# Weighing the values of two heads: alternating matmuls in place of one head after the other

## The chip, the cores and the metric

The kernel runs on all 8 cores of one Trainium2 chip. The time of a run is the device time of the slowest core in microseconds (us). Each core computes 64 of the 512 tokens to the end; what concerns all tokens (keys, values, the recurrence) every core computes for itself, so the cores do not talk to each other, and each reads all weights.

## What is computed

One hybrid decoder block for 512 tokens of width 2048, in float32: two token mixers side by side (a gated linear recurrence with 8 heads, and an attention with 16 query heads on 4 key/value heads of width 64), merged by sigmoid gates, and then a SwiGLU layer of width 5632. The attention adds three parts with a gate each; with 512 tokens every block of keys is selected and the window covers all of them, so two of the parts are full causal attentions over different keys and values, and one attends to 31 compressed blocks:

```python
p_c = masked_softmax(s_c, end_pos[None, :] <= t[:, None])
o_cmp = jnp.einsum('bkgtn,bknd->btkgd', p_c.astype(v_cmp.dtype), v_cmp)
...
o_slc = jnp.einsum('bkgtn,bktnd->btkgd', p_s.astype(vg.dtype), vg)
...
o_win = jnp.einsum('bkgtn,bknd->btkgd', p_w.astype(vwc.dtype), vwc)

o = gc[..., 0:1] * o_cmp + gc[..., 1:2] * o_slc + gc[..., 2:3] * o_win
```

## The kernel before

The program is written by hand for each engine, with semaphores between them. What sets the order of the work is a stream of units of the weights (`STREAM`; a unit is 256 input rows by 512 columns of float32, 512 KB). SyncE loads unit after unit into a ring of slots, each when the unit before it in that slot has been used (`unit_done`). The ring has 8 slots at first; 23 more come in as the tokens' activations are no longer needed: 4 after the last score, 1 after the last values are weighed, and 2 with each unit of the round `I1`. ScalarE rounds a unit to a high part (`split_hi`, L1004), VectorE subtracts to get the low part (`split_lo`, L1341), both three units ahead of TensorE. The tokens' rounds (`C`, `F0`, `F1`, `K`, `V`, `I0`, `I1`) compute a block of 512 columns for all 512 tokens: 24 matmuls of 512 columns per unit. Between their units stand, in the rounds `I0` and `I1`, two units each of blocks that only the core's own 64 tokens need (4 matmuls each). What follows `I1` needs only own tokens: a little work per unit of weights.

On every engine a function `side` puts the attention's work between the units. The attention takes 16 steps `k`, two for each pair of heads `hp`: `b` = 0 are the selected keys and values, `b` = 1 those of the window. Two steps begin in each unit of `I0` and `I1`, one ahead of its first and one ahead of its second 12 matmuls. At position `k` TensorE issues, in this order: `weigh_values(k - 4)`, the transposes of the probabilities `turn_probs(k - 2)` (L547), and `score(k)`. VectorE takes the maximum (L1452), ScalarE the exponential (L1067), VectorE scales (L1462); ScalarE copies the transposed probabilities from PSUM bank 5 to one of two buffers `PT` (`take_probs`, L1091), for which the values of two steps before must have been weighed.

`weigh_values` (PSUM bank 7) is the place of the change. The two heads of a pair write the same 64 columns of the bank, head 0 on partitions 0 to 63 and head 1 on partitions 64 to 127. Each head has 4 matmuls, one for each 128 tokens of the past (`Vb` stationary, 64 columns; `PT` moving, 64 columns), and in even steps one more ahead of them, with the compressed values `VC` on 32 partitions. Before, head 0 has all of its matmuls, then head 1. The last matmul of head 1 signals `v_done`. Those who wait for `v_done` are ScalarE in `take_probs`, VectorE ahead of the copy of a finished pair out of bank 7 (`OBF`, L1628, every second step), and VectorE in `take_in` of `I1`. All matmuls are issued through a helper, so their line in the profile is L498; the tiles tell them apart. A float32 matmul leaves two records in the profile.

Of the kernel before, what the change touches and what calls it, by code (L numbers as in the profile page):

```python
# [32 lines left out]
OWN = T // CORES  # L33
# [6 lines left out]
NT = T // P  # L40
HEADS = 8
KV = 4
DH = 64
# [92 lines left out]
STEPS = 2 * PAIRS  # L136
# [17 lines left out]
def step_of(name, q, s):  # L154

    if name in ("I0", "I1"):
        return 16 * int(name[1]) + 2 * q + s
    return None


def hybrid_block(nc, w, x_t, x_own, w_gate, vecs, consts, mask, rope_k, pe, w2, b2, g_post, g_postf, out):
    with ExitStack() as ctx:
        def sem(name):
            return ctx.enter_context(nc.semaphore(name))
# [18 lines left out]
        def small(name, shape, dt=F32):  # L183
            size = int(np.prod(shape[1:])) * (2 if dt == BF16 else 4)
            t = nc.alloc_sbuf_tensor_at(name, shape, dt, offset=base + small_at[0])
            small_at[0] += -(-size // 32) * 32
            assert small_at[0] <= int(Z_AT * KB)
            return t
# [21 lines left out]
        VC = small("v_cmp", [NC, KV, DH])  # L210
# [14 lines left out]
        def z(name, shape, dt, kb):  # L225
            return at(name, shape, dt, Z_AT + kb)
# [56 lines left out]
        Vb = z("values", [P, NT, 2, KV, DH], F32, 52)  # L283
        PB = [z(f"probs{i}", [P, T], F32, 36 + 2 * i) for i in range(3)]
        PT = [z("probs_t0", [P, NT, P], F32, 42), z("probs_t1", [P, NT, P], F32, 60)]
        PC = z("probs_cmp", [P, PAIRS, NC], F32, 40)
        PCT = z("probs_cmp_t", [NC, PAIRS, P], F32, 72)
# [20 lines left out]
        ps = ctx.enter_context(nc.psum_tensor("ps", [P, 8, T], F32))  # L308
# [29 lines left out]
            "own_f_ready", "ln_done", "px_ready", "dec_done", "qk_ready", "lev_done", "att_taken", "eb_ready", "qe_ready"))  # L338
        krot_done, k_ready, ks_ready = sem("krot_done"), sem("k_ready"), sem("keys_parts_ready")
        cs_done, cmax_ready, cexp_done, pc_ready = (sem(n) for n in ("cs_done", "cmax_ready", "cexp_done", "pc_ready"))  # L340
        s_done, max_ready, exp_done, p_ready, v_done, o_ready, v_ready = (sem(n) for n in (
            "s_done", "max_ready", "exp_done", "p_ready", "v_done", "o_ready", "v_ready"))
        ob_hi, ob_lo, st_done, st_ready, it_ready, ro_done, osq_ready, omean_done, ostd_ready, oa_ready, oa_hi, oa_lo = (
            sem(n) for n in ("ob_hi_ready", "ob_lo_ready", "st_done", "st_ready", "it_ready", "ro_done", "osq_ready",
                             "omean_done", "ostd_ready", "oa_ready", "oa_hi_ready", "oa_lo_ready"))
# [47 lines left out]
        def flat(t):  # L393
            return t.rearrange("p a b -> p (a b)")
# [101 lines left out]
        def _(pe_):  # L496
            def mm(o, l, r, start, stop):
                return nc.tensor.matmul(o, l, r, start=start, stop=stop, skip_group_check=True)  # L498
# [53 lines left out]
            def weigh_values(k):  # L552
                hp, b = k // 2, k % 2
                kv = hp // 2

                pe_.wait_ge(turn_taken, prob_turn_no[k])
                if k == 0:
                    pe_.wait_ge(v_ready, 1)
                if b == 0:

                    pe_.wait_ge(o_ready, hp)
                for hh in range(2):
                    o = ps[DH * hh:DH * hh + DH, 7, 0:OWN]
                    cols = slice(OWN * hh, OWN * hh + OWN)
                    if b == 0:
                        mm(o, VC[:, kv, :], PCT[:, hp, cols], True, False)
                    for c in range(NT):
                        last_mm = mm(o, Vb[:, c, b, kv, :], PT[k % 2][:, c, cols], False, b == 1 and c == NT - 1)
                last_mm.then_inc(v_done, 1)

            def level(lev):
                if lev == 0:
# [50 lines left out]
            def side(name, q, s):  # L623
# [77 lines left out]
                if k is not None:  # L701
                    if 0 <= k - VALUE_LAG < STEPS:
                        weigh_values(k - VALUE_LAG)
                    if 0 <= k - TURN_LAG < STEPS:
                        turn_probs(k - TURN_LAG)
                        prob_turn_no[k - TURN_LAG] = turns[0]
                    if k < STEPS:
                        score(k)
# [202 lines left out]
            for u, (name, q) in enumerate(STREAM):  # L911
                if name in ROUND_NAMES:
                    all_tokens(u, name, q)
                elif name in OWN_BLOCKS:
                    n = OWN_BLOCKS.index(name)
# [14 lines left out]
                elif name in LATE:  # L930
                    n = LATE.index(name)
# [56 lines left out]
        def _(act):  # L988
# [29 lines left out]
            def turned():  # L1018
                turns[0] += 1
                act.wait_ge(turn_done, turns[0])  # L1020
# [65 lines left out]
            def take_probs(k):  # L1086
                turned()
                prob_turn[k] = turns[0]
                if k >= 2:
                    act.wait_ge(v_done, k - 1)  # L1090
                act_fn(flat(PT[k % 2][:]), ps[:, 5, :], ACT.Copy).then_inc(turn_taken, 1)  # L1091

# [34 lines left out]
            def side(name, q):  # L1127
# [74 lines left out]
                for s in range(2):  # L1202
                    if (name, q, s) in TURN_AT:
                        take_turn(TURN_AT[name, q, s])
                    k = step_of(name, q, s)
                    if k is not None:
                        if 0 <= k - TURN_LAG < STEPS:
                            take_probs(k - TURN_LAG)
                        if k < STEPS:
                            exponentiate(k)  # L1210
# [117 lines left out]
        def _(dve):  # L1328
# [23 lines left out]
            def wait_bank(name, c):  # L1352

                if c < 3:
                    dve.wait_ge(bank_done, 3 * ROUND_NAMES.index(name) + c + 1)
                else:
                    dve.wait_ge(unit_done, AT[name, 7] + 1)
# [92 lines left out]
            def maxima(k):  # L1450
                dve.wait_ge(s_done, k + 1)
                nc.vector.tensor_reduce(negmax[:, k % 4:k % 4 + 1], ps[:, 6, :], AX.X, MAX, negate=True).then_inc(max_ready, 1)  # L1452

            def weigh(k):
                hp, b = k // 2, k % 2
                r = slice(k % 4, k % 4 + 1)
                dve.wait_ge(exp_done, k + 1)
                dve.reciprocal(rsum[:, r], expsum[:, r])
                then()
                tt(rsum[:, r], rsum[:, r], gates[:, hp, 1 + b:2 + b], MUL)  # L1460
                then()
                ts(PB[k % 3][:], PB[k % 3][:], rsum[:, r], None, MUL).then_inc(p_ready, 1)  # L1462

            def take_in(half):
                if half:

                    dve.wait_ge(v_done, STEPS)
                for c in range(NT):
                    wait_bank(f"I{half}", c)
                    o = ts(IT[:, half, c, :], ps[:, c, :], rtm[:, c:c + 1], None, MUL)  # L1470
                    o.then_inc(pre_taken, 1)
                dve.wait_ge(pre_taken, 24 + 4 * half)
                dve.sem_inc(it_ready, 1)

            def side(name, q):
# [57 lines left out]
                if here == ("F1", 0):  # L1533
                    dve.wait_ge(crot_done, 1)
                    c, s = (con[0:DH, k:k + NC].unsqueeze(1).to_broadcast([DH, KV, NC]) for k in (K_CC, K_SC))
# [50 lines left out]
                if name == "V" and 1 <= q <= 4:  # L1586
                    kv = q - 1
# [30 lines left out]
                for s in range(2):  # L1618
                    k = step_of(name, q, s)
                    if k is not None:  # L1620
                        if k < STEPS:
                            maxima(k)
                        if 0 <= k - 1 < STEPS:
                            weigh(k - 1)
                        if 0 <= k - VALUE_LAG < STEPS and (k - VALUE_LAG) % 2:
                            hp = (k - VALUE_LAG) // 2
                            dve.wait_ge(v_done, 2 * hp + 2)
                            dve.tensor_copy(OBF[:, hp, :], ps[:, 7, 0:OWN]).then_inc(o_ready, 1)  # L1628
                if here in SPLIT_AT:
                    what = SPLIT_AT[here]  # L1630
                    if what == "q":
                        for half in range(2):
# [4 lines left out]
                            o = tt(QL[:, v, :], QT[:, v, :], QH[half][:].bitcast(F32), SUB)  # L1637
# [6 lines left out]
                if here in (("I0", 7), ("I1", 7)):  # L1644
                    take_in(int(name[1]))
# [103 lines left out]
            for u, (name, q) in enumerate(STREAM):  # L1749
                if not DIRECT[u]:  # L1750
                    split_lo(SPLIT_NO[u] + LEAD)
                side(name, q)
# [117 lines left out]
```

## Time and profile before

| | |
|---|---|
| median of 3 runs | 1041.52 us (1040.31 to 1057.74) |
| span of the profiled execution, slowest core (core 4) | 1046.8 us |
| spans of the 8 cores | 1023.0 to 1046.8 us |
| TensorE, matmuls busy | 983.1 us, 94% |
| TensorE, weight loads (beside the matmuls) | 732.8 us, 70% |
| VectorE, ScalarE, GpSimd busy | 724.7, 607.9, 42.8 us |
| moved by DMA | 275.30 MB, mean 263 GB/s |

The profile lists one execution. Busy times are sums of records and overlap: a matmul's record lasts from its start to its modelled end, while the next may have started, so what a series costs is read from where the records start. The page cuts the span into 40 slices of 26.2 us each; a digit is the busy share in tenths. PEclk is the clock granted to TensorE as a share of the full one. PE stands for matmuls and PEld for the loading of stationary operands, DVE for VectorE, ACT for ScalarE, SPq for SyncE's queue that issues the loads.

### The profile page before, as it was taken

To read this page: it belongs to the slowest core of one execution; us is meant where nothing else is said; L and a number is where in the kernel's file an instruction comes from. 1 tells how busy PE (TensorE), PEld (TensorE's weight loads), DVE (VectorE), ACT (ScalarE), POOL (GpSimd) and SP (SyncE) were. 2 spreads that over 40 slices of the span, in tenths; PEclk is the share of its full clock that TensorE was granted. 3 is DMA by queue.
4 is the path that set the end of the run, shared out by engine and by line. 5 is a ranking of instruction groups with operands and counts; after the bars stand their busy time and mean duration, and the time that the engine had idled before them with its cause. 6 is when DMAs were issued, how large, how long until landed. Compare 5 with 4: busy or idle time off the path is not lost.

```text
span 1046.8 us, 11982 instructions; the slowest of 8 cores (1023.0 to 1046.8 us)
## 1 busy us (share of the span) xinstructions
PE 983.1 (94%) x4417; PEld 732.8 (70%) x4425; DVE 724.7 (69%) x847; ACT 607.9 (58%) x743; POOL 42.8 (4%) x53
## 2 busy tenths in 40 slices
PE   8999999999999999999999999899999888878785
PEld 6888888888877867778888756565766556644442
DVE  5868546577878765454454988796898677766675
ACT  4745444565555554444445776786777666665564
POOL 5500000000000000000000000000000000000000
PEclk9888888999999999999998999998999898999999
DMA  8857556676668875337999999999999999999994
GB/s 268 265 152 218 164 169 181 188 220 197 181 201 242 264 215 146 120 121 255 317 330 330 332 324 340 321 335 330 325 337 323 340 329 332 334 329 336 322 340 147
DMA packets 77706, 275.30 MB, mean 263 GB/s; under 512 B 8896, under 2 KB 8944, under 8 KB 77584
## 3 DMA queue, kind: packets, MB, share of 16 engines
q1 hardware_dynamic: 75648, 270.18, 81.1%
q0 software_dynamic: 2000, 4.36, 1.7%
q8 instruction: 35, 0.57, 0.2%
q14 instruction: 23, 0.19, 0.1%
HBM read 270.84 MB, written 0.52 MB: 259 GB/s over the span
## 4 chain that ended last, share of the span: by engine, by line
PE 64%; DMA 21%; DVE 8%; ACT 4%; issue 2%; SPq 1%; DVEq 0%; ACTq 0%
PE ps L498 62%; DMA w_raw<-in_w 21%; DVE w_lo L1341 7%; ACT w_hi L1004 3%; PE ps L547 1%; SPq L420 1%; DVE up_out L1711 0%; PE ps L606 0%; DVEq L1334 0%; SPq L425 0%; DVE y L1761 0%; DVE hidden_parts L1350 0%; DVE negmax L1452 0%; ACT junk L1116 0%; DVE gated_b L1667 0%
## 5 line engine op out<-in xcount | busy, mean ns | idle before, releaser
L1341 DVE TENSOR_TENSOR w_lo<-w_raw,w_hi 128x1024 fp32r<-128x1024 f32 x463 | 554.9, 1230 | 243.4 <-ACT w_hi L1004 240.2
L1004 ACT ACTIVATE w_hi<-w_raw 128x1024 fp32r<-128x1024 f32 x463 | 474.0, 1053 | 322.9 <-PE ps L498 238.6
L498 PE MATMUL ps<-w_hi,h_parts 128*128 128x512 f32 x308 | 140.3, 455 | 6.4 <-DVE w_lo L1341 5.9
L498 PE MATMUL ps<-w_lo,h_parts 128*128 128x512 f32 x308 | 126.5, 411 | 0.0
L498 PE MATMUL ps<-x_hi,w_hi 128*128 128x512 f32 x256 | 107.2, 423 | 3.6 <-ACT w_hi L1004 3.2
L498 PE MATMUL ps<-x_hi,w_lo 128*128 128x512 f32 x256 | 105.1, 415 | 0.0
L498 PE MATMUL ps<-x_lo,w_hi 128*128 128x512 f32 x256 | 104.8, 414 | 0.0
L498 PE MATMUL ps<-w_hi,hidden_parts 128*128 128x512 f32 x154 | 69.4, 450 | 22.8 <-DVE w_lo L1341 21.8
L498 PEld LDWEIGHTS ps<-w_hi,h_parts 128*128 128x128 f32 x308 | 61.4, 199 | 40.8 <-DVE w_lo L1341 23.8
L498 PE MATMUL ps<-w_hi,own_x_parts 128*128 128x512 f32 x224 | 89.2, 398 | 0.0
L498 PE MATMUL ps<-w_lo,own_x_parts 128*128 128x512 f32 x224 | 89.0, 397 | 0.0
L498 PE MATMUL ps<-w_hi,x_hi 128*128 128x512 f32 x192 | 79.6, 414 | 0.0
L498 PE MATMUL ps<-w_hi,x_lo 128*128 128x512 f32 x192 | 75.1, 391 | 0.0
L498 PE MATMUL ps<-w_lo,x_hi 128*128 128x512 f32 x192 | 75.0, 391 | 0.0
L498 PEld LDWEIGHTS ps<-w_lo,h_parts 128*128 128x128 f32 x308 | 61.3, 199 | 16.0 <-issue 4.6
L498 PEld LDWEIGHTS ps<-w_hi,hidden_parts 128*128 128x128 f32 x154 | 29.4, 191 | 57.2 <-DVE w_lo L1341 47.2
L498 PEld LDWEIGHTS ps<-x_hi,w_hi 128*128 128x128 f32 x256 | 52.4, 205 | 14.7 <-ACT w_hi L1004 3.4
L498 PE MATMUL ps<-w_lo,hidden_parts 128*128 128x512 f32 x154 | 61.7, 401 | 0.0
L498 PEld LDWEIGHTS ps<-x_hi,w_lo 128*128 128x128 f32 x256 | 52.6, 206 | 10.9
L498 PEld LDWEIGHTS ps<-x_lo,w_hi 128*128 128x128 f32 x256 | 52.4, 205 | 9.8
L498 PEld LDWEIGHTS ps<-w_hi,own_x_parts 128*128 128x128 f32 x224 | 43.3, 193 | 9.7 <-DVE w_lo L1341 0.2
L498 PEld LDWEIGHTS ps<-w_lo,own_x_parts 128*128 128x128 f32 x224 | 43.3, 193 | 8.6
(318 smaller groups left out, 1134.8 us busy)
## 6 DMA issues: line engine op xcount, KB each, us to landing
w_raw<-in_w SPq DMA_DIRECT2D x504, 512.0 KB, 13.5
x_in<-in_x_t SPq DMA_DIRECT2D x8, 512.0 KB, 12.8
cmp_in_k<-cmp_in_k POOLq DMA_DIRECT2D x2, 256.0 KB, 6.4
cmp_in_v<-cmp_in_v POOLq DMA_DIRECT2D x2, 256.0 KB, 8.6
rope_k<-in_rope_k POOLq DMA_DIRECT2D x1, 512.0 KB, 7.3
keys_hi_over_lo<-keys_hi POOLq DMA_DIRECT2D x4, 128.0 KB, 4.4
keys_hi_over_lo<-keys POOLq DMA_DIRECT2D x4, 128.0 KB, 6.7
keys_lo_over_hi<-keys POOLq DMA_DIRECT2D x4, 128.0 KB, 5.0
```

What stands on the lines that cost most here:

```text
L420: sp.dma_start(raw[r][:], w[u]).then_inc(landed[r], 16)
L498: return nc.tensor.matmul(o, l, r, start=start, stop=stop, skip_group_check=True)
L547: o = nc.tensor.transpose(ps[:, 5, c * P:(c + 1) * P], PB[k % 3][:, c * P:(c + 1) * P], ident)
L1004: act_fn(whi[n % SPLIT_RING][:], raw[r][:], ACT.Copy).then_inc(hi_ready, 1)
L1341: tt(low[r][:], raw[r][:], whi[p][:].bitcast(F32), SUB).then_inc(lo_ready, 1)
```

## The change

The two heads' matmuls alternate: in an even step first the compressed one of head 0 and of head 1, then for each 128 tokens head 0 and head 1. The operands, the sums and their number stay the same, and so does the order within a head. Each head's last matmul signals a semaphore of its own, head 0 `v_done_first` and head 1 `v_done`, and all who waited for `v_done` wait for both.

```diff
--- before.py
+++ after.py
@@ -338,8 +338,8 @@
             "own_f_ready", "ln_done", "px_ready", "dec_done", "qk_ready", "lev_done", "att_taken", "eb_ready", "qe_ready"))
         krot_done, k_ready, ks_ready = sem("krot_done"), sem("k_ready"), sem("keys_parts_ready")
         cs_done, cmax_ready, cexp_done, pc_ready = (sem(n) for n in ("cs_done", "cmax_ready", "cexp_done", "pc_ready"))
-        s_done, max_ready, exp_done, p_ready, v_done, o_ready, v_ready = (sem(n) for n in (
-            "s_done", "max_ready", "exp_done", "p_ready", "v_done", "o_ready", "v_ready"))
+        s_done, max_ready, exp_done, p_ready, v_done_first, v_done, o_ready, v_ready = (sem(n) for n in (
+            "s_done", "max_ready", "exp_done", "p_ready", "v_done_first", "v_done", "o_ready", "v_ready"))
         ob_hi, ob_lo, st_done, st_ready, it_ready, ro_done, osq_ready, omean_done, ostd_ready, oa_ready, oa_hi, oa_lo = (
             sem(n) for n in ("ob_hi_ready", "ob_lo_ready", "st_done", "st_ready", "it_ready", "ro_done", "osq_ready",
                              "omean_done", "ostd_ready", "oa_ready", "oa_hi_ready", "oa_lo_ready"))
@@ -559,14 +559,16 @@
                 if b == 0:
 
                     pe_.wait_ge(o_ready, hp)
-                for hh in range(2):
-                    o = ps[DH * hh:DH * hh + DH, 7, 0:OWN]
-                    cols = slice(OWN * hh, OWN * hh + OWN)
-                    if b == 0:
-                        mm(o, VC[:, kv, :], PCT[:, hp, cols], True, False)
-                    for c in range(NT):
-                        last_mm = mm(o, Vb[:, c, b, kv, :], PT[k % 2][:, c, cols], False, b == 1 and c == NT - 1)
-                last_mm.then_inc(v_done, 1)
+                o = [ps[DH * hh:DH * hh + DH, 7, 0:OWN] for hh in range(2)]
+                cols = [slice(OWN * hh, OWN * hh + OWN) for hh in range(2)]
+                if b == 0:
+                    for hh in range(2):
+                        mm(o[hh], VC[:, kv, :], PCT[:, hp, cols[hh]], True, False)
+                for c in range(NT):
+                    for hh in range(2):
+                        done = mm(o[hh], Vb[:, c, b, kv, :], PT[k % 2][:, c, cols[hh]], False, b == 1 and c == NT - 1)
+                        if c == NT - 1:
+                            done.then_inc((v_done_first, v_done)[hh], 1)
 
             def level(lev):
                 if lev == 0:
@@ -1087,6 +1089,7 @@
                 turned()
                 prob_turn[k] = turns[0]
                 if k >= 2:
+                    act.wait_ge(v_done_first, k - 1)
                     act.wait_ge(v_done, k - 1)
                 act_fn(flat(PT[k % 2][:]), ps[:, 5, :], ACT.Copy).then_inc(turn_taken, 1)
 
@@ -1464,6 +1467,7 @@
             def take_in(half):
                 if half:
 
+                    dve.wait_ge(v_done_first, STEPS)
                     dve.wait_ge(v_done, STEPS)
                 for c in range(NT):
                     wait_bank(f"I{half}", c)
@@ -1624,6 +1628,7 @@
                             weigh(k - 1)
                         if 0 <= k - VALUE_LAG < STEPS and (k - VALUE_LAG) % 2:
                             hp = (k - VALUE_LAG) // 2
+                            dve.wait_ge(v_done_first, 2 * hp + 2)
                             dve.wait_ge(v_done, 2 * hp + 2)
                             dve.tensor_copy(OBF[:, hp, :], ps[:, 7, 0:OWN]).then_inc(o_ready, 1)
                 if here in SPLIT_AT:
```

On TensorE, the first even step (round `I0`, between the last own-token matmuls ahead of a unit and the transposes of `turn_probs`). A row names the line, the operation, output and operands, columns and rows of the tile, and how often it is issued. Before:

```order
L498 MATMUL ps<-w_lo_85,own_x_parts 128x512
L498 MATMUL ps<-probs_cmp_t,v_cmp 64x64 [waits o_ready,v_ready,turn_taken]
L498 MATMUL ps<-probs_t_210,values 64x64 x4
L498 MATMUL ps<-probs_cmp_t,v_cmp 64x64
L498 MATMUL ps<-probs_t_210,values 64x64 x4
L547 MATMUL ps<-consts,probs_209 128x128 [waits p_ready,turn_taken]
```

And now:

```order
L498 MATMUL ps<-w_lo_85,own_x_parts 128x512
L498 MATMUL ps<-probs_cmp_t,v_cmp 64x64 [waits o_ready,v_ready,turn_taken]
L498 MATMUL ps<-probs_cmp_t,v_cmp 64x64
L498 MATMUL ps<-probs_t_210,values 64x64 x8
L547 MATMUL ps<-consts,probs_209 128x128 [waits p_ready,turn_taken]
```

The second compressed matmul has moved up past the first head's four, and the two groups of four have become one of eight, in which the heads alternate. The rows of an odd step read alike before and now (eight matmuls of values), as the heads have the same operands' names.

On ScalarE, in the round `I0`, where the transposed probabilities are copied (L1091, now L1094). Before:

```order
L1091 ACTIVATE probs_t_210<-ps 128x512 [waits v_done,turn_done]
L1067 ACTIVATE probs_208,expsum<-ps,negmax 128x512 [waits turn_done,max_ready]
L1091 ACTIVATE probs_t_211<-ps 128x512 [waits v_done,turn_done]
L1067 ACTIVATE probs_209,expsum<-ps,negmax 128x512 [waits turn_done,max_ready]
L1084 ACTIVATE keys_hi<-keys 128x512 [waits keys_parts_ready,k_ready]
```

And now:

```order
L1094 ACTIVATE probs_t_210<-ps 128x512 [waits v_done,v_done_first,turn_done]
L1069 ACTIVATE probs_208,expsum<-ps,negmax 128x512 [waits turn_done,max_ready]
L1094 ACTIVATE probs_t_211<-ps 128x512 [waits v_done,v_done_first,turn_done]
L1069 ACTIVATE probs_209,expsum<-ps,negmax 128x512 [waits turn_done,max_ready]
L1086 ACTIVATE keys_hi<-keys 128x512 [waits keys_parts_ready,k_ready]
```

Nothing has moved there; the copies wait for one semaphore more.

## Rows read from the trace of the kernel before

**Rows 1.** The page: span, busy times, and the 40 slices of DMA.
```profile
span 1046.8 us, 11982 instructions; the slowest of 8 cores (1023.0 to 1046.8 us)
...
PE 983.1 (94%) x4417; PEld 732.8 (70%) x4425; DVE 724.7 (69%) x847; ACT 607.9 (58%) x743; POOL 42.8 (4%) x53
...
DMA  8857556676668875337999999999999999999994
```

**Rows 2.** Instructions on the tile of values, slowest core: durations, first and last start.
```profile
L498 PE MATMUL ps<-probs_t,values x256: 222/222/271, 392.9 to 490.3; 128*64 128x64 f32 x128
```

**Rows 3.** Stretches: length, busy PE, PEld, DVE, ACT, POOL; clock, DMA share, GB/s.
```profile
385.00:395.00 10.00, 9.83 (x58) 7.37 (x57) 5.54 (x11) 5.11 (x8) 1.02 (x2) 1.00 0.72 193
465.00:475.00 10.00, 10.00 (x71) 7.55 (x70) 6.39 (x11) 4.90 (x7) 0.00 (x0) 1.00 0.14 41
485.00:495.00 10.00, 10.00 (x69) 8.12 (x69) 3.40 (x5) 2.63 (x4) 0.00 (x0) 1.00 0.82 276
495.00:505.00 10.00, 10.00 (x45) 8.14 (x44) 6.12 (x6) 7.85 (x9) 0.00 (x0) 1.00 0.92 242
505.00:515.00 10.00, 10.00 (x50) 8.41 (x49) 4.71 (x5) 3.92 (x5) 0.00 (x0) 1.00 1.00 323
```

**Rows 4.** Waits from 380 to 500 us, SyncE's queue and TensorE: total, times, longest.
```profile
SPq L420 <- PE ps L498: 110.0, 28, 11.9
...
PE ps L547 <- DVE probs L1462: 0.2, 1, 0.2
```

**Rows 5.** The same tile on core 0, then on core 6.
```profile
L498 PE MATMUL ps<-probs_t,values x256: 222/222/271, 371.5 to 469.0; 128*64 128x64 f32 x128
...
L498 PE MATMUL ps<-probs_t,values x256: 222/222/271, 373.1 to 470.6; 128*64 128x64 f32 x128
```

**Rows 6.** Spans and mean granted clock of four cores.
```profile
core 0: 1029.3 us, clock 0.967
...
core 4: 1046.8 us, clock 0.950
core 5: 1044.6 us, clock 0.951
core 6: 1023.0 us, clock 0.977
```

**Rows 7.** Timeline of TensorE in an even step: start us, us from first start to last end.
```profile
392.61 0.32 PE L498 MATMUL ps<-probs_cmp_t,v_cmp 32*64 32x64 f32 x2
392.86 0.68 PE L498 MATMUL ps<-probs_t,values 128*64 128x64 f32 x8
393.47 0.32 PE L498 MATMUL ps<-probs_cmp_t,v_cmp 32*64 32x64 f32 x2
393.73 0.68 PE L498 MATMUL ps<-probs_t,values 128*64 128x64 f32 x8
394.33 0.33 PE L547 MATMUL ps<-consts,probs 128*128 128x128 f32 x1
...
393.14 0.40 PE L498 MATMUL ps<-probs_t,values 128*64 128x64 f32 x4
```

**Rows 8.** Timeline of TensorE in an odd step.
```profile
398.74 0.97 PE L498 MATMUL ps<-probs_t,values 128*64 128x64 f32 x16
399.64 0.33 PE L547 MATMUL ps<-consts,probs 128*128 128x128 f32 x1
```

**Rows 9.** Timeline of VectorE and ScalarE around the even step at 406 us.
```profile
405.26 3.50 DVE L1341 TENSOR_TENSOR w_lo<-w_raw,w_hi 128x1024 fp32r<-128x1024 f32 x3 [1.31 <-ACT w_hi L1004]
...
408.30 0.60 ACT L1091 ACTIVATE probs_t<-ps 128x512 f32<-128x512 f32 x1 [1.17 <-PE ps L547]
...
410.24 0.49 DVE L1462 TENSOR_SCALAR probs<-probs,rsum 128x512 f32<-128x512 f32 x1
```

**Rows 10.** Timeline of TensorE: that step's score, and the next step's transposes.
```profile
408.63 0.50 PE L498 MATMUL ps<-keys_hi_over_lo,q_lo 64*128 64x512 f32 x1
...
412.91 0.65 PE L547 MATMUL ps<-consts,probs 128*128 128x128 f32 x4
```

## Prediction

> **What bounds the kernel now.** The page of the profile comes first: TensorE is busy 94% of a span of 1046.8 us, and the DMA row of its slices stands at 3 to 7 in slices 15 to 19 and at 9 from slice 20 to the last but one [rows 1]. So there are two regimes, and the question is in which one the changed lines run. The list of one tile's instructions answers it: the matmuls that weigh the values run from 392.9 to 490.3 us on the slowest core, core 4 [rows 2]. Those are 256 records for 128 matmuls of two records each.
>
> The table of stretches shows what limits each side of that time [rows 3]. Between 385 and 495 us TensorE is busy 9.83 to 10.00 us of every 10 shown, at a granted clock of 1.00, while the DMA engines are at 0.14 from 465 to 475 us and still come down to 0.82 and 0.92 as late as 485 to 505 us. From 505 us on their share is 1.00, and the 9s of the page go on to the end [rows 1, 3]. The waits of SyncE's queue say the same from the other side: it spends 110.0 us of the 120 from 380 to 500 us waiting for TensorE to give back slots of the weight ring, and TensorE's own list of waits in that time is one of 0.2 us [rows 4]. So ahead of about 505 us the order of TensorE's work sets the time, and afterwards the stream of weights sets it, starting from the moment at which TensorE has given back the slots. All changed instructions lie ahead of that moment.
>
> Does an earlier start reach the end? The trace has the reverse test in it: core 4 had a lower clock early on and starts to weigh its values 21.4 us later than core 0 and 19.8 us later than core 6 (392.9 against 371.5 and 373.1) [rows 2, 5]. It ends 17.5 and 23.8 us after them [rows 6]. From 0.82 to 1.20 of an offset in this stage is there at the end; I take 1.
>
> **The change, even steps.** An even step is, in order of time, two records for head 0's compressed values, eight for its values, the same for head 1, and then the transposes of L547 [rows 7]. Transposes start 1.72 us after the step does (392.61 to 394.33). Starts count here, since a record's 0.222 us is latency that the next ones overlap. The pieces: 0.25 from the compressed pair to the values, 0.61 from the eight records of values to what follows (392.86 to 393.47), and both once more. Within the eight, four records last 0.40 us together, so they start (0.40 - 0.222)/3 = 0.059 us apart; the eight start within 0.68 - 0.222 = 0.46, and 0.15 is lost at the end, each time the shape of the tile (32\*64, 128\*64, 128\*128 in the rows) changes.
>
> The new order has the two compressed matmuls together and then eight matmuls of values that alternate between the heads. Two of the four changes of shape inside the step go. What the heads then cost each other is not shown for this step, but it is in the odd one.
>
> **Odd steps.** There both heads are of one shape, and all 16 records last 0.97 us, so they start within 0.97 - 0.222 = 0.75 us [rows 8]. One head alone takes 0.46 [rows 7]; two in a row at 0.059 would take 0.46 + 8 x 0.059 = 0.93. The difference of 0.18 is three records: head 1, which writes the other 64 partitions of the bank, starts while three records of head 0 have yet to come. So two heads do run side by side, each at its own pace, but only where the records of both are near each other in the queue. Alternating puts them there from the first to the last. I take full overlap: both heads in the time of one.
>
> The Trainium skill has a rule that speaks against this: "TensorE: Matmul & The Clock Gate", The mechanism, says that a weight load overlaps matmuls in flight only where the row group differs, and that matmuls start and end strictly in order. Both heads use all 128 rows, so by that rule 16 records would take 0.93, where this trace has 0.75; the row decides for me. By the same page ("Per-tile semaphore increment" in its table) an increment costs some 26 ns, an estimate of 0.4 us for 16 more of them; no row here shows one, and it is left out of the sum.
>
> - Even step: 1.72 becomes 0.25 + 0.61 = 0.86, saving 0.86.
> - Odd step: from 398.74 to 399.64, 0.90, becomes 0.61, saving 0.29.
> - Eight of each: 8 x (0.86 + 0.29) = **9.2 us** of TensorE.
>
> **The new semaphore.** TensorE issues no more instructions, 16 matmuls only signal in addition. ScalarE waits for one more value ahead of each copy of L1091 from the third on, VectorE ahead of eight copies and once ahead of the recurrent values. Behind them are the splits of the weights on both engines. TensorE issues both heads' last matmuls ahead of the transposes that the copy of L1091 waits for anyway (1.17 us idle [rows 9]), and ahead of the score that VectorE reduces before its copy, so the second value is there by then. Uncovered, the nearest row is a whole wait of 0.2 us [rows 4]: 16 of them would be 3.2 us, which would leave 6.0 of the gain, inside the range.
>
> **What is late next.** In the even step at 406 us VectorE splits weights until 408.76, and the score that it reduces next ends at 408.63 + 0.50 = 409.13 [rows 9, 10]. With 0.86 taken out the score is there at 408.27, so VectorE, not TensorE, starts the maxima, 0.41 us earlier than now instead of 0.86. That chain (maximum, exponential, scaling) is wanted at the next transposes: ready at 410.24 + 0.49 - 0.41 = 410.32, wanted at 412.91 - 0.86 - 0.29 = 411.76 [rows 9, 10]. 1.4 us remain, so the 9.2 us stay whole.
>
> **Sum.** 1046.8 - 9.2 = 1037.6 us for this execution. It lies 5.3 above the median of the runs, 1041.52, so the prediction is 1041.5 - 9.2 = **1032.3 us**.
>
> **The rivals.**
> - *Partial overlap.* Head 1 always waits until the two records of head 0's matmul have started (0.107 + 0.059 = 0.17 late, 0.107 being 0.46 - 6 x 0.059, the first gap of a chain), and the compressed pair the same (0.11). For it: the overlap seen reached over three records only. Even steps save 0.86 - 0.28 = 0.58, odd ones 0.12: 5.6 us, 1035.9. Chance 0.13.
> - *No overlap,* as the page's rule has it, only fewer changes of shape. Even: 0.25 + 0.12 + 0.61 + 0.47 = 1.45, saving 0.27; odd: 0.61 + 0.47 = 1.08, losing the 0.18 it has now. 8 x 0.09 = 0.7 us, 1040.8. Against it stand the 0.75 us of the odd step. Chance 0.08.
> - *Slower.* Going from one half of the bank to the other costs as much as the change of shape ahead of a new head does now: 0.15, and 0.107 to the second record, against 0.059 twice, so 0.14 more per change. There are 7 changes in an odd and 8 in an even step, 120 in all: 16.7 - 0.7 = 16 us slower, 1057.5. It decides from 0.7/120 = 6 ns per change on. Against it: the one such change in the odd step costs nothing. Chance 0.05.
> - *Swallowed.* VectorE and ScalarE set the pace of a step, or the weights do, and the time stays at 1041.5. Against it: the 1.4 us of slack, and DMA shares of 0.14 to 0.92 with the ring full. Chance 0.06.
>
> **How the numbers follow.** Full overlap has the remaining 0.68: 0.82 to 1.20 of 9.2 us are 7.5 to 11.0, so 1030.5 to 1034.0 by itself. Partial overlap and no overlap take the range up to 1041. Downwards it needs room for the state of the core that ends last: cores 4 and 5 end at 1046.8 and 1044.6 us at mean clocks of 0.950 and 0.951, cores 0 and 6 at 1029.3 and 1023.0 us at 0.967 and 0.977 [rows 6], and a median in which no core has that would be lower. I let the range reach to 1026. A difference of 2%, which is about what a measurement of this kernel can tell from no change, is 20.8 us: no case with a worked price reaches it on either side, so faster gets 0.02 for such a shift of the clocks, slower 0.02, and within 2% 0.96.
>
> **What would show it right or wrong.** In the timeline of an odd step the 16 records of values should last about 0.68 us together instead of 0.97, with the transposes 0.61 us after their first. In an even step there should be one group of four compressed records and one of 16 of values, and 0.86 us from the first to the transposes. The weighing should stretch over 97.4 - 9 = 88 us from its first to its last record. 16 records in 1.15 us would be the case without overlap, over 2 us the slower one. If the groups are as short as I say and the stretch is not, the gain has become a wait, and the first record of a transpose or score will show an idle time released by VectorE. If the stretch is shorter by 9 us and the end is not, the weights' stream did not start earlier, and SyncE's waits for TensorE ahead of 500 us will be shorter by as much.

## The result and the profile after

| | before | changed |
|---|---|---|
| median of 4 runs | 1041.54 us | 1032.10 us |
| range of the undisturbed runs | 1040.31 to 1041.56 us | 1030.86 to 1032.73 us |
| span of the profiled execution | 1046.8 us | 1029.7 us |

The ratio is 0.9911, with a 95% interval from 0.9894 to 0.9927: 9.3 us less, and within 2%. (The comparison leaves out runs in which a die was disturbed, as 1057.74 and 1075.55 us.) The two spans differ by more, 17 us, and they are no measure of the change: in the profiled execution of before, cores 4 and 5 had a granted clock of 0.92 over the first 370 us and start to weigh their values at 392.9 and 391.2 us, the other six at 371.5 to 374.9; in the profiled execution of the changed kernel every core had 0.99 or 1.00. The other six cores of before end at 1023.0 to 1030.3 us, those of the changed kernel at 1018.2 to 1029.7. The clocks of the runs behind the median of before are not on record, so a low clock in them can't be ruled out; the size of the gain is therefore also taken from the comparisons on other chips below. The change itself is read inside the steps.

The even step, from the timeline of TensorE in the changed kernel (core 1, the slowest; start us, us from first start to last end, then engine, line and operation with the number of records):

```profile
377.34 0.33 PE L498 MATMUL ps<-probs_cmp_t,v_cmp 32*64 32x64 f32 x4
377.60 0.69 PE L498 MATMUL ps<-probs_t,values 128*64 128x64 f32 x16
378.21 0.66 PE L547 MATMUL ps<-consts,probs 128*128 128x128 f32 x4
```

This answers to [rows 7]. Four groups have become two. The 16 records of both heads' values last 0.69 us; head 0's eight alone lasted 0.68. From the first record to the transposes 0.87 us have passed, where it was 1.72. Now the odd step of the same view:

```profile
382.62 0.69 PE L498 MATMUL ps<-probs_t,values 128*64 128x64 f32 x16
383.24 0.33 PE L547 MATMUL ps<-consts,probs 128*128 128x128 f32 x1
```

Against [rows 8], 16 records in 0.69 us in place of 0.97, and 0.62 to the transposes in place of 0.90. All 16 steps have the numbers of their kind: 8 x (0.85 + 0.28) = 9.0 us of TensorE. The tile of values shows the sum (durations in ns, first and last start in us, form):

```profile
L498 PE MATMUL ps<-probs_t,values x256: 222/222/270, 377.6 to 466.1; 128*64 128x64 f32 x128
```

The same 256 records stretch over 88.5 us; in [rows 2] they stretched over 97.4. The other cores agree, with 97.4 or 97.5 us before and 88.4 or 88.5 now. A record is as long as before, 222 ns, so nothing got faster; more of them are under way at a time. The score of the even step at 389.5 us ends with this record in TensorE's timeline:

```profile
391.36 0.49 PE L498 MATMUL ps<-keys_hi_over_lo,q_lo 64*128 64x512 f32 x1
```

And this is what VectorE does around it, from its own timeline:

```profile
391.13 1.22 DVE L1344 TENSOR_TENSOR w_lo<-w_raw,w_hi 128x1024 fp32r<-128x1024 f32 x1
392.26 0.68 DVE L1455 TENSOR_REDUCE negmax<-ps 128x1 f32<-128x512 f32 x1
...
393.32 0.49 DVE L1465 TENSOR_SCALAR probs<-probs,rsum 128x512 f32<-128x512 f32 x1
```

The score ends at 391.85 us, and VectorE takes its maximum at 392.26 without idle time, straight after a split of weights: it is VectorE that is late now, by 0.41 us. The chain ends at 393.81 us and the transposes want it at 395.36 (from the timeline), so in this step 1.5 us of slack remain. TensorE's own list of waits from 370 to 480 us is empty: no wait has come up.

The stretches around the end of the weighing (length, busy us of PE, PEld, DVE, ACT, POOL with counts; clock, DMA share, GB/s):

```profile
455.00:465.00 10.00, 10.00 (x80) 8.23 (x79) 3.84 (x5) 3.94 (x5) 0.00 (x0) 1.00 0.97 265
465.00:475.00 10.00, 10.00 (x57) 7.98 (x57) 3.72 (x4) 5.65 (x6) 0.00 (x0) 1.00 0.96 308
475.00:485.00 10.00, 10.00 (x45) 8.19 (x45) 4.10 (x4) 4.69 (x7) 0.00 (x0) 1.00 1.00 317
```

TensorE is busy throughout, and the DMA share reaches 1.00 from 475 us, where [rows 3] had it from 505. Of these 30 us, 9 are the change and 15 the late start of core 4 in the execution of before (392.9 against 377.6 us). The first experiment has the old order with no late start, and there the share gets to 1.00 some 10 us later than here.

### The profile page after: what moved, and what is told of

Its sections match the earlier page's. It is cut to its first block, busy times and chain, and to the rows that moved or that the text cites. A ratio compares the mean times of both kernels' runs of the same rounds, so it can differ in the third digit from the quotient of the medians.

```text
span 1029.7 us, 11998 instructions; the slowest of 8 cores (1018.2 to 1029.7 us)
## 1 busy us (share of the span) xinstructions
PE 960.8 (93%) x4425; PEld 708.9 (69%) x4425; DVE 728.3 (71%) x847; ACT 607.0 (59%) x743; POOL 39.9 (4%) x53
## 4 chain that ended last, share of the span: by engine, by line
PE 60%; DMA 24%; DVE 9%; ACT 4%; issue 2%; SPq 1%; DVEq 1%; ACTq 0%
PE ps L498 58%; DMA w_raw<-in_w 24%; DVE w_lo L1344 6%; ACT w_hi L1006 3%; PE ps L547 1%; SPq L420 1%; DVEq L1337 1%; PE ps L608 0%; DVE x_in L1509 0%; DVE up_out L1716 0%; DVE y L1766 0%; ACT x_in L1016 0%; DVE hidden_parts L1353 0%; DVE x_in L1512 0%; DVE negmax L1455 0%
## 5 line engine op out<-in xcount | busy, mean ns | idle before, releaser
L498 PE MATMUL ps<-x_hi,w_hi 128*128 128x512 f32 x256 | 102.9, 407 | 2.2 <-ACT w_hi L1006 2.0
L498 PE MATMUL ps<-x_hi,w_lo 128*128 128x512 f32 x256 | 98.8, 390 | 0.0
L498 PE MATMUL ps<-x_lo,w_hi 128*128 128x512 f32 x256 | 98.6, 389 | 0.0
L498 PEld LDWEIGHTS ps<-x_hi,w_hi 128*128 128x128 f32 x256 | 49.0, 192 | 13.8 <-ACT w_hi L1006 2.2
L498 PEld LDWEIGHTS ps<-x_hi,w_lo 128*128 128x128 f32 x256 | 48.0, 188 | 10.4
L498 PEld LDWEIGHTS ps<-x_lo,w_hi 128*128 128x128 f32 x256 | 48.3, 189 | 9.4
```

## The experiments

They ran on three other chips, on which the kernel before takes 1031.9 to 1032.3 us and not 1041.5. So each is given as a ratio to the kernel before on the same chip (with its 95% interval). The expectations were written with the times of the first chip in them; their differences carry over, their absolute times do not.

**Only the semaphore.** The old order with the new signals and waits:

```diff
...
-                last_mm.then_inc(v_done, 1)
+                    done.then_inc((v_done_first, v_done)[hh], 1)
...
```

> The order of before (head 0, then head 1), but each head's last matmul signals a semaphore of its own and all wait for both. Theory of overlap (the gain of 9.4 us comes from the two heads running side by side and from fewer changes of shape): nothing is gained or lost, 1041.5 us, within 0.5 us of before; even step 1.72 us, odd step 0.90 us from first record to transposes, as before. Rival (signals and waits are part of the change in time): each of 16 signals and some 23 waits costs up to 0.05 to 0.2 us, 1 to 3 us slower than before.

Ratio 1.0004 (0.9988 to 1.0021). The odd step is that of before:

```profile
384.06 0.97 PE L498 MATMUL ps<-probs_t,values 128*64 128x64 f32 x16
384.95 0.33 PE L547 MATMUL ps<-consts,probs 128*128 128x128 f32 x1
```

The signals and waits cost nothing that the steps or the time show; by the interval alone up to 2.2 us would still be possible. The first record of values starts at 378.2 us here, nearly where it does in the changed kernel (377.6), so these stretches can stand beside those of the changed kernel above:

```profile
475.00:485.00 10.00, 10.00 (x56) 8.28 (x57) 3.72 (x4) 5.82 (x6) 0.00 (x0) 1.00 0.76 284
485.00:495.00 10.00, 10.00 (x46) 8.21 (x45) 4.44 (x5) 4.91 (x6) 0.00 (x0) 1.00 1.01 328
```

The DMA engines are busy throughout from 485 us, in the changed kernel from 475. The counterpart, the changed order with one semaphore:

```diff
-                        if c == NT - 1:
-                            done.then_inc((v_done_first, v_done)[hh], 1)
+                last_mm.then_inc(v_done, 1)
```

> The changed order with one semaphore as before, signalled by head 1's last matmul alone. Theory: the semaphore has no part in the gain and costs nothing, the ratio to before is that of the change, 0.991, even step 0.88 and odd step 0.62 us. Rival (the sixteen signals cost something on TensorE): 0.4 to 1 us less than the change, ratio 0.990.

Ratio 0.9907 (0.9889 to 0.9925); even step 0.88, odd step 0.62 us, to 0.01 us those of the change. The rival's ratio, 0.990, lies in this interval too; what speaks against it is that the steps are as long with one signal as with two. So the whole gain is in the order.

**Where the order saves: the odd steps alone.**

```diff
-                if b == 0:
-                    for hh in range(2):
-                        mm(o[hh], VC[:, kv, :], PCT[:, hp, cols[hh]], True, False)
-                for c in range(NT):
-                    for hh in range(2):
...
+                if b == 0:
+                    for hh in range(2):
+                        mm(o[hh], VC[:, kv, :], PCT[:, hp, cols[hh]], True, False)
+                        for c in range(NT):
+                            done = mm(o[hh], Vb[:, c, b, kv, :], PT[k % 2][:, c, cols[hh]], False, False)
...
+                else:
+                    for c in range(NT):
+                        for hh in range(2):
```

> Only the odd steps alternate, the even steps keep head 0 and then head 1. Theory: 8 x 0.28 = 2.3 us less than before, ratio 0.998, even step 1.72 us, odd step 0.62. Rival (a gain in TensorE's time of a step is kept in part, since VectorE then starts its maximum late): less than 1 us, ratio above 0.999.

Ratio 0.9983 (0.9973 to 0.9993), which is 1.8 us; the odd step takes 0.62 us, the even one 1.72. Both are as the theory had them; the rival (ratio above 0.999) has only the edge of the interval.

**Where the order saves: the shape of the tile alone.** The two compressed matmuls stand together, the heads' values one after the other:

```diff
-                for c in range(NT):
-                    for hh in range(2):
+                for hh in range(2):
+                    for c in range(NT):
```

> The two compressed matmuls stand together, but then head 0 has its four matmuls of values and after it head 1 its four. Theory: two changes of shape less per even step, and the heads overlap by three records at their seam, as in the odd steps of before: even step 0.25 + 0.75 + 0.15 = 1.15 us in place of 1.72, odd step unchanged at 0.90; 8 x 0.57 = 4.6 us less, 1036.9 us, half of the gain of the whole change. Rival (the gain is the alternating alone): 1041.5 us. Rival (the gain is the shape alone): all of it, 1032.1 us.

Ratio 0.9950 (0.9934 to 0.9965), 5.2 us, outside both rivals. Its even step in the timeline of TensorE:

```profile
373.00 0.33 PE L498 MATMUL ps<-probs_cmp_t,v_cmp 32*64 32x64 f32 x4
373.26 0.97 PE L498 MATMUL ps<-probs_t,values 128*64 128x64 f32 x16
374.16 0.33 PE L547 MATMUL ps<-consts,probs 128*128 128x128 f32 x1
```

1.16 us in place of 1.72. Part of this is the two changes of shape that are gone; another part is that they had kept the heads from overlapping at all. With 32\*64 between them, head 1's values in [rows 7] begin only after all of head 0's; here they pass three records of head 0, as in the odd step.

**Is it the halves of the partitions?** Head 1 writes partitions 0 to 63 as well, in other columns:

```diff
-                o = [ps[DH * hh:DH * hh + DH, 7, 0:OWN] for hh in range(2)]
+                o = [ps[0:DH, 7, OWN * hh:OWN * hh + OWN] for hh in range(2)]
```

> The changed order, but head 1 writes partitions 0 to 63 too, in the next 64 columns of the bank (so head 1's part of the attention is missing from what is read later). Theory: the overlap needs the two halves of partitions. Without it 16 records start 0.059 us apart: odd step 0.46 + 0.47 + 0.15 = 1.08 us, even step 1.45 us; 0.7 us less than before, 1040.8 us. Rival (it is enough that consecutive matmuls do not add to the same columns): steps as in the changed kernel, 0.62 and 0.88 us, 1032.1 us.

Ratio 0.9992 (0.9977 to 1.0008): with everything else of the change in place, no gain is left that the time can show. (Head 1's part is missing from what this kernel returns.) Its odd step:

```profile
383.07 1.15 PE L498 MATMUL ps<-probs_t,values 128*64 128x64 f32 x16
384.15 0.33 PE L547 MATMUL ps<-consts,probs 128*128 128x128 f32 x1
```

16 records in 1.15 us, 1.08 to the transposes, worse than the 0.90 of before, as even the seam's overlap is lost. Its even step is 1.45 us. So these matmuls run side by side if they write different halves of the partitions, and it is not enough that consecutive ones add to different places of the bank. Both heads of a pair load the same `Vb`, in the change as here, so a shared operand does not explain the overlap either. Whether it is the loading, the multiplying or the writing that needs a half of its own, no run shows.

**Is the second head free?** Head 1's matmuls are left out, and so its part of the attention:

```diff
...
-                    for hh in range(2):
-                        done = mm(o[hh], Vb[:, c, b, kv, :], PT[k % 2][:, c, cols[hh]], False, b == 1 and c == NT - 1)
...
+                    done = mm(o, Vb[:, c, b, kv, :], PT[k % 2][:, c, cols], False, b == 1 and c == NT - 1)
```

> Head 1's matmuls are left out altogether, with the second semaphore (head 1's part of the attention is missing). Theory: in the changed kernel the second head is free, so half of the matmuls less gain nothing: odd step 0.61, even step 0.86 us, 1032.1 us, as the changed kernel. Rival (each record has its price in the changed kernel too, 0.463/15 = 0.031 us): 8 x (8 + 10) x 0.031 = 4.4 us less, 1027.7 us.

Ratio 0.9910 (0.9882 to 0.9939). The time of the whole kernel is that of the change; the rival's 4.4 us more would be 0.9868, outside the interval. The odd step:

```profile
379.94 0.68 PE L498 MATMUL ps<-probs_t,values 128*64 128x64 f32 x8
380.55 0.33 PE L547 MATMUL ps<-consts,probs 128*128 128x128 f32 x1
```

0.61 us for one head, 0.62 for two (0.609 and 0.616 from the starts of the records). The second costs 7 ns.

**How near must the heads be?** Blocks of two matmuls of one head, then two of the other:

```diff
-                for c in range(NT):
-                    for hh in range(2):
+                for c, hh in [(c0 + i, hh) for c0 in (0, 2) for hh in range(2) for i in range(2)]:
```

> Each head has two matmuls (four records) in a row before the other has its two. Theory: three records may be passed, as at the seam of before, so head 1 starts once the first of head 0's four records has gone, some 0.1 us late, and from there on both are always within reach: odd step 0.62 to 0.72 us, even step 0.88 to 0.98, ratio 0.991 to 0.993. Rival (only what is next in the queue can overlap): at each seam three records overlap and the rest runs alone, odd step 0.46 + 0.47 + 0.15 - 3 x 0.18 would be the most; with one seam in three lost, 0.72 to 0.90 us, ratio 0.993 to 0.995.

Ratio 0.9913 (0.9897 to 0.9929). The odd step:

```profile
379.77 0.73 PE L498 MATMUL ps<-probs_t,values 128*64 128x64 f32 x16
380.44 0.33 PE L547 MATMUL ps<-consts,probs 128*128 128x128 f32 x1
```

0.67 us, and 0.93 in the even step: 0.05 more than when the heads alternate each time, about the pitch of one record. A reach of about three records past waiting ones describes the seam of before and this order too.

**Further along the same line.** If entering another shape costs, one run of values for two steps is cheaper than two runs. The even step's values are weighed at the odd step's place, and a third buffer holds its transposed probabilities until then:

```diff
-        PB = [z(f"probs{i}", [P, T], F32, 36 + 2 * i) for i in range(3)]
-        PT = [z("probs_t0", [P, NT, P], F32, 42), z("probs_t1", [P, NT, P], F32, 60)]
+        PB = [z(f"probs{i}", [P, T], F32, 36 + 2 * i) for i in range(2)]
+        PT = [z("probs_t0", [P, NT, P], F32, 42), z("probs_t1", [P, NT, P], F32, 60), z("probs_t2", [P, NT, P], F32, 40)]
...
-                    if 0 <= k - VALUE_LAG < STEPS:
+                    if 0 <= k - VALUE_LAG < STEPS and (k - VALUE_LAG) % 2:
+                        weigh_values(k - VALUE_LAG - 1)
                         weigh_values(k - VALUE_LAG)
```

> On top of the change: the even step is weighed together with the odd one behind it, at the odd one's place, so that one run of 4 compressed and 32 value records stands for two runs. It needs a third buffer for transposed probabilities, which comes out of the three for probabilities (two are enough, as the transposes of a step stand ahead of the score that refills its buffer). Theory (entering and leaving another shape costs 0.09 and 0.15 us and the first pair of a chain 0.1): a pair of steps takes 0.32 + 0.72 + 0.47 + 0.15 = 1.66 us and 0.22 to 0.32 at the even place, in place of 0.32 + 0.88 + 0.32 + 0.62 = 2.13, so 8 x 0.15 to 0.25 = 1.2 to 2.0 us less than the change, ratio 0.9895. Rival (the later weighing of the even steps makes a wait, on the copy of the pair or on the buffers): 0.991 or more.

Ratio 0.9890 (0.9875 to 0.9905). The run of a pair, and the transposes at the even place, which now follow own-token matmuls:

```profile
377.86 0.33 PE L498 MATMUL ps<-probs_cmp_t,v_cmp 32*64 32x64 f32 x4
378.12 1.15 PE L498 MATMUL ps<-probs_t,values 128*64 128x64 f32 x32
379.20 0.33 PE L547 MATMUL ps<-consts,probs 128*128 128x128 f32 x1
...
385.12 0.39 PE L498 MATMUL ps<-w_lo,own_x_parts 128*128 128x512 f32 x1
385.35 0.60 PE L547 MATMUL ps<-consts,probs 128*128 128x128 f32 x4
```

The run takes 1.34 us as worked out. The even place came out cheaper than in the theory: 0.23 us from the last big matmul to the transposes is at the low end of the 0.22 to 0.32, and the four transposes last 0.60 us in place of 0.66, which I had not counted. They now follow matmuls of their own shape. So a pair of steps saves 0.29 us over the change and not 0.15 to 0.25. Since the intervals of this kernel and of the change come from different chips, both ran once more side by side.

> The changed kernel once more, beside the one that weighs two steps at once, on one chip. Theory: ratio to before 0.991, even step 0.88, odd step 0.62 us, 12.13 us from one even step to the next in place of 13.25.

> Two steps weighed at once, a second time. From its first trace a pair of steps takes 11.84 us in place of 12.13 with the change and 13.25 before, so 8 x 0.29 = 2.3 us less than the change and 11.3 less than before: ratio 0.989. Rival (the later weighing gives something back behind the rounds): as the change, 0.991.

The change: 1022.05 us, ratio 0.9904 (0.9886 to 0.9922). Two steps at once: 1018.27 us, ratio 0.9875 (0.9860 to 0.9891). The medians are 3.8 us apart where the traces explain 2.3. The intervals just touch, so that it is faster than the change is likely by both comparisons, and its size is not settled. It is the fastest version of this study, faster than before beyond doubt.

**All of them together.** What a step saves on TensorE in the trace, times its number, against what the ratio makes of the time of before on its chip (the steps are rounded to 0.01 us, so the saved time is good to about 0.1):

| kernel | even, odd step, us | saved on TensorE | measured |
|---|---|---|---|
| before | 1.72, 0.90 | 0 | 0 |
| only the semaphore | 1.72, 0.90 | 0 | -0.4 |
| both heads in one half | 1.45, 1.08 | 0.7 | 0.8 |
| odd steps alternate | 1.72, 0.62 | 2.2 | 1.8 |
| compressed pair first | 1.16, 0.90 | 4.5 | 5.2 |
| blocks of two | 0.93, 0.67 | 8.2 | 9.0 |
| the change | 0.87, 0.62 | 9.0 | 9.3; again 9.9 |
| the change with one semaphore | 0.87, 0.62 | 9.0 | 9.6 |
| one head only | 0.86, 0.61 | 9.2 | 9.3 |
| two steps at once | from one run to the next 11.84 (377.86 to 389.70), before 13.25 | 11.3 | 11.4; again 12.9 |

The intervals are 1 to 3 us wide to either side, so neighbours in the table are not told apart by their times, but the measured column follows the saved one over its whole length. The profiles of the ten runs on the other chips show the same from the other side: from the last record of values to the end of a core they have 552.2 to 555.3 us (median of the 8 cores), whatever had been saved before. So a us of TensorE in this stage is about a us of the kernel.

## Why the prediction was right

The forecast was 1032.3 us and 9.2 us gained; 1032.1 and 9.3 (7.6 to 11.0 by the interval) were measured. On two other chips the same order gave 9.6 and 9.9. That the time came out within 0.2 us is luck: the interval is 1.7 us wide to either side, and in the two profiled executions on the first chip the cores need 555.9 us before and 561.0 after the change from the last record of values to their end (medians), a difference larger than any between the ten runs on the other chips.

- *TensorE bounds the stage, and an earlier end of it reaches the end.* Shown by the table: nine kernels with 0 to 11 us saved there have their savings in the time, where the offsets between cores had left 0.82 to 1.20 us of each us. The offsets were a weak support, as the cores of one execution end up to 7 us apart even where none starts late (1023.0 and 1030.3 us).
- *Even step 0.86, odd step 0.61.* 0.87 and 0.62 were found; the second head starts 7 ns behind the first, in the values and once more in the compressed pair, which I had set to nothing. Over eight steps of each kind that is the 0.2 us between 9.2 and 9.0.
- *Full overlap from a seam of three records.* This was the boldest step, as before showed 0.18 us of it in half of the steps and none in the others. Leaving a head out (0.61 against 0.62) shows that it is full; putting both in one half (1.08) shows that it is the halves. Against that kernel the overlap alone is worth 8 x (0.58 + 0.46) = 8.3 of the 9.0 us. The Trainium skill's rule ("TensorE: Matmul & The Clock Gate", The mechanism), by which a weight load overlaps matmuls in flight only where the row group differs, does not hold for this pattern: both heads use all 128 rows, and both their loads and matmuls interleave. The Trainium skill's figure for an increment (same page, "The cost: per-tile semaphore tail"), some 26 ns each behind the last matmul, does not show in when the next matmuls start: 0.62 us with one signal and with two. The advice of the Trainium skill for small outputs (same page, "Why this matters for your kernels"), to place each at partitions of its own so that they fall into different column groups, agrees with what was measured here.
- *Changes of shape.* From the last start in one shape to the first in the next, 0.15 us in [rows 7], where records of one shape start 0.06 apart; so a change costs 0.09 of it, and the first gap of the new chain (0.107 in place of 0.059) another 0.05. "TensorEngine Tiling (Array Packing)", Key Properties, says in the Trainium skill that a change of the tiling mode drains the engine while a change of the tile does not; the traces agree: 0.15 us ahead of another shape, and no such gap between the halves. What I had not spelled out is that with such a change between the heads they did not overlap at all: in the even steps of before not one record of head 1 passes one of head 0. The split of the 9 us is that 4.5 come with the compressed pair put first and the other 4.5 with the alternating.
- *The semaphore is free, VectorE becomes late by 0.4 us and has 1.4 in reserve.* 1.0004 (0.9988 to 1.0021) and unchanged steps for the first; 0.41 us late and 1.5 in reserve, in the one step read, for the second.

The rivals: *partial overlap* (5.6 us), *no overlap* (0.7) and *slower* all fell with the 0.69 us of the 16 records; *swallowed* fell with the time. The case of no overlap is the kernel with both heads in one half: its steps, 1.45 and 1.08 us, are those worked out for this rival, and its time (0.8 us less than before, 0.7 worked out) can't be told from no change.

## What to carry to other kernels

Where matmuls have stationary operands of 64 columns and write either half of the partitions, issue the halves alternately: here the second half's matmuls cost 7 ns in 0.6 us, but in two blocks of eight records only three overlapped, and none with another shape between them. Group small matmuls by the shape of their tile, since at each change 0.15 us passed to the next start instead of 0.06, on an engine that bounded the stage. And work out such a gain from where records start, not from how long they are or how busy the engine is: the records kept their 222 ns, and the engine was at 10.00 of 10 us before and after.

## What the runs showed that was not expected

The same kernel before took 1041.5 us on one chip and 1031.9 to 1032.3 on three others, a difference as large as what the whole change brings; only ratios taken on one chip say anything here. Where the 10 us go was not followed up. And matmuls do not start in the order of issue when they write different halves: at the seam of the old order head 1's first record starts while three of head 0's, issued earlier, have yet to start. (The records do not name the head. In the odd step of [rows 8] a second record of 0.27 us, a length that otherwise only the first of the 16 has, starts 0.29 us after the first, and head 0's pace of 0.058 us goes on beside it for three more starts, at 0.34, 0.40 and 0.46.) One signal on the last matmul issued would therefore rest on the two halves ending in order, and the alternating order with a signal for each head does not need that. The kernel with one semaphore returned the right result, which is no proof that the order always holds.
